# A blockwise triangular inverse on one core: the transpose updated by products, or made by PE transposes

### Which function is being tuned?

```python
a_mat = jnp.einsum("bhnid,bhnjd->bhnij", k_beta, k) * decay_strict
eye = jnp.eye(CHUNK, dtype=jnp.float32)
t_inv = lax.linalg.triangular_solve(eye + a_mat, jnp.broadcast_to(eye, a_mat.shape),
                                    left_side=True, lower=True)
u = t_inv @ (v * beta[..., None])
w = t_inv @ (k_beta * jnp.exp(g)[..., None])
```

### What does the change do?

Each level now updates `gy` alone by products. For the first five levels `gx` is made from the updated `gy`: four PE transposes into the PSUM banks 2 and 3, which held the products before, and an ACT copy from there. PE transposes step `g - 2` at the end of its turn `g`, and ACT copies it behind its copy of step `g`'s `gp`. The DVE's subtraction into `gx` is gone, and `xy_done` counts one update a step.

```diff
-        updated = lambda g: 2 * g if g <= N_LEVEL - TT else N_LEVEL - TT + g
 ...
@@ PE, level_first
                     pe.wait_ge(lv_done, g + 1)
-                    if g < TT:
-                        pe.wait_ge(x0_done, c + 1)
-                    else:
-                        pe.wait_ge(xy_done, updated(g - TT + 1))
+                    pe.wait_ge(x0_done, g + 1)
@@ PE, level_second
                     if g >= 2:
-                        pe.wait_ge(xy_done, updated(g - 1))
+                        pe.wait_ge(xy_done, g - 1)
                     for h in range(GH):
-                        if g < N_LEVEL - TT:
-                            pe.matmul(PS[:, 2 + g % 2, hs(h)], gy[:, c, hs(h)], gp[:, c, hs(h)], start=True, stop=True)
                         mm = pe.matmul(PS[:, 4 + g % 2, hs(h)], gp[:, c, hs(h)], gy[:, c, hs(h)], start=True, stop=True)
                     mm.then_inc(xx_ready, 1)
+
+                def turned_back(g):
+
+                    c = g % TT
+                    pe.wait_ge(xy_done, g + 1)
+                    if g >= 2:
+                        pe.wait_ge(x0_done, TT + g - 1)
+                    for h in range(GH):
+                        mm = pe.transpose(PS[:, 2 + g % 2, hs(h)], gy[:, c, hs(h)], cc("ident"))
+                    mm.then_inc(x0_ready, 1)
@@ PE, the loop over steps
                     if g:
                         level_second(g - 1)
+                    if 2 <= g < G - TT + 2:
+                        turned_back(g - 2)
@@ PE, behind the loop
-                    pe.wait_ge(xy_done, updated(G - TT + c + 1))
+                    pe.wait_ge(xy_done, G - TT + c + 1)
                     if c == 0:
-                        pe.wait_ge(x0_done, TT)
+                        pe.wait_ge(x0_done, G)
@@ ACT, the loop over steps
                     act.activation(gp[:, g % TT, :], bank(g % 2), ACT.Copy).then_inc(lp_done, 1)
+                    if 2 <= g < N_LEVEL - TT + 2:
+                        act.wait_ge(x0_ready, TT + g - 1)
+                        act.activation(gx[:, (g - 2) % TT, :], bank(2 + g % 2), ACT.Copy).then_inc(x0_done, 1)
@@ DVE, the loop over steps
                     if g >= TT:
-                        dve.wait_ge(xy_done, updated(g - TT + 1))
-                    if g < N_LEVEL - TT:
-                        dve.tensor_tensor(gx[:, c, :], gx[:, c, :], bank(2 + g % 2), ALU.subtract).then_inc(xy_done, 1)
+                        dve.wait_ge(xy_done, g - TT + 1)
                     dve.tensor_tensor(gy[:, c, :], gy[:, c, :], bank(4 + g % 2), ALU.subtract).then_inc(xy_done, 1)
```

More of the change, by code:

```diff
@@ L980, in _ @@
                 pe.wait_ge(w_lo_done, n + 14)
-                pe.wait_ge(xy_done, updated(G))
+                pe.wait_ge(xy_done, G)
                 pe.wait_ge(u_done, TT)
```

### Where does the old version spend its time?

The page is one execution under the profiler, slowest core; times in us unless marked ns, Lnnn a source line. Parts: engine busy times, 40 slices in busy tenths (PEclk is TensorE's granted clock), DMA queues, the critical chain, the costliest instruction groups (busy, mean ns, idle before and its releaser), DMA issues.

```text
span 2381.4 us, 25486 instructions
## 1 busy us (share of the span) xinstructions
PE 2264.1 (95%) x9824; PEld 1763.5 (74%) x9824; DVE 1154.4 (48%) x1443; ACT 721.4 (30%) x907; POOL 29.5 (1%) x60
## 2 busy tenths in 40 slices
PE   6999999999899999999989999999899887999996
PEld 4868687786588888678868888877668865878875
DVE  7645353535677233344543323367577755422424
ACT  3221121213333122222233312245554324322311
POOL 0000000000000000000000000000000000000000
PEclk7999999999999999999999999999799999999998
DMA  7132322223376222222222232222101001232221
GB/s 308 71 120 88 119 88 87 102 70 119 107 286 243 104 88 89 88 88 88 88 82 95 88 105 89 88 104 89 36 18 36 19 21 68 88 106 89 88 96 45
DMA packets 32748, 231.88 MB, mean 97 GB/s; under 512 B 3760, under 2 KB 4016, under 8 KB 5552
## 3 DMA queue, kind: packets, MB, share of 16 engines
q1 hardware_dynamic: 23904, 171.98, 20.4%
q0 software_dynamic: 6912, 50.33, 5.5%
q10 hardware_dynamic: 1872, 8.73, 1.0%
HBM read 228.93 MB, written 2.10 MB: 97 GB/s over the span
## 4 chain that ended last, share of the span: by engine, by line
PE 89%; DVE 7%; ACT 2%; issue 1%; DMA 1%; DVEq 0%; POOL 0%; ACTq 0%; POOLq 0%
PE PS L470 26%; PE PS L471 25%; PE PS L472 25%; PE PS L593 3%; PE PS L584 2%; PE PS L819 1%; DVE rv L1587 1%; PE PS L934 1%; PE PS L847 1%; DVE cv L1940 1%; PE PS L946 1%; DMA ada_raw<-ada 1%; DVE w_lo L1484 1%; PE PS L945 1%; PE PS L779 1%
## 5 line engine op out<-in xcount | busy, mean ns | idle before, releaser
L1484 DVE TENSOR_TENSOR w_lo<-raw,w_hi 128x2048 fp32r<-128x2048 f32 x162 | 371.0, 2290 | 684.0 <-ACT w_hi L1058 683.9
L470 PE MATMUL PS<-act_hi,w_hi 128*128 128x512 f32 x1632 | 656.4, 402 | 40.7 <-DVE act_lo L1497 23.4
L471 PE MATMUL PS<-act_lo,w_hi 128*128 128x512 f32 x1632 | 649.5, 398 | 0.0
L472 PE MATMUL PS<-act_hi,w_lo 128*128 128x512 f32 x1632 | 648.9, 398 | 0.0
L1058 ACT ACTIVATE w_hi<-raw 128x2048 fp32r<-128x2048 f32 x162 | 310.1, 1915 | 1104.2 <-PE PS L472 1095.1
L470 PEld LDWEIGHTS PS<-act_hi,w_hi 128*128 128x128 f32 x1632 | 309.3, 190 | 123.7 <-issue 36.1
L471 PEld LDWEIGHTS PS<-act_lo,w_hi 128*128 128x128 f32 x1632 | 309.4, 190 | 76.3 <-issue 2.2
L472 PEld LDWEIGHTS PS<-act_hi,w_lo 128*128 128x128 f32 x1632 | 308.9, 189 | 75.9
L470 PE MATMUL PS<-hid_hi,w_hi 128*128 128x512 f32 (+1 forms) x672 | 266.1, 396 | 0.9 <-ACT sg L1445 0.9
L472 PE MATMUL PS<-hid_hi,w_lo 128*128 128x512 f32 (+1 forms) x672 | 265.5, 395 | 0.0
L471 PE MATMUL PS<-hid_lo,w_hi 128*128 128x512 f32 (+1 forms) x672 | 265.5, 395 | 0.0
(11 more groups left out here) (358 smaller groups left out, 2274.2 us busy)
## 6 DMA issues: line engine op xcount, KB each, us to landing
raw<-slabs SPq DMA_DIRECT2D x162, 1024.0 KB, 4.7
ada_raw<-ada POOLq DMA_DIRECT2D x44, 1024.0 KB, 5.1
early_raw<-ada POOLq DMA_DIRECT2D x4, 1024.0 KB, 21.3
toep<-decay ACTq DMA_DIRECT2D x5, 768.0 KB, 4.2
x<-x_t ACTq DMA_DIRECT2D x1, 2048.0 KB, 9.7
out_t<-x SPq DMA_DIRECT2D x4, 512.0 KB, 2.6
rs<-ctx_t ACTq DMA_DIRECT2D x1, 1024.0 KB, 14.2
con<-consts ACTq DMA_DIRECT2D x1, 642.0 KB, 3.8
```

The lines of the kernel that those rows point to most:

```text
L470: pe.matmul(o, w[0], a[0], start=first, stop=False)
L471: pe.matmul(o, w[0], a[1], start=False, stop=False)
L472: return pe.matmul(o, w[1], a[0], start=False, stop=last)
L1484: dve.tensor_tensor(w_lo[:, k % 2, :], raw[:, k % 2, :], w_hi[:, k % 2, :].bitcast(F32), ALU.subtract).then_inc(w_lo_done, 1)
```

### How long did it take before?

| | |
|---|---|
| median of 3 runs | 2381.33 us (2378.72 to 2381.5) |
| the profiled execution, own time | 2383.04 us |
| its span | 2381.4 us |
| PE busy | 2264.1 us (95%) |
| DVE busy | 1154.4 us (48%) |
| ACT busy | 721.4 us (30%) |
| chain that ended last: PE, DVE, ACT | 89%, 7%, 2% |

### What did the forecast say?

The prediction took TensorE's order of work to set the pace where the change acts: 9.2 us gained on PE, less 0.7 us for ACT, 8.5 us in sum, giving 2372.8 us, range 2368.5 to 2378.0.

### Did it help?

Run time stayed within half a per cent, down by 0.4%.

The changed kernel takes 2372.56 us (median of 5, 2370.68 to 2374.08) against 2381.5 us (median of 5, 2378.72 to 2386.42): the ratio is 0.996, with a 95% interval of 0.9948 to 0.9973. The profiled execution spans 2370.3 us.

The account below looks back on a forecast made before the run.

Parts of the forecast that it names:

- The transposes' cost: Level loop on PE: in twenty of 24 steps four transposes cost about 0.43 us, replacing four products of 0.89 us.
- The sum behind the 2.68: PE's old level-loop step: first product's eight passes, 0.89 us, plus eight update pairs of 0.22 us, given as 2.68 us.
- The DVE off the path, PE's whole 9.2 us on it: Level loop: PE's saving, 20 x (0.89 - 0.43) = 9.2 us, counts whole; DVE's twenty lost subtractions of 0.69 us count nothing.
- The mask waits stay: Level loop: PE's waits on the DVE's level mask, 5.6 us in all, come mostly from long DVE work and remain.
- ACT falling behind, 0.7 us: Level loop: 0.7 us taken off the gain for ACT being late where it also loads tables or splits slabs.
- the rival that had ACT late in each of the twenty steps: ACT delivers gp behind the new copy; PE waits 0.60 us a step, 12 us against 9.2, about 2384 us; slower: 0.08.
- 8.5 were forecast: Net gain from the level loop: 9.2 us of PE passes less 0.7 us for ACT, 8.5 us in sum.

### Why the time came out as forecast, and where the reasoning did not hold

**The main cause.** PE has less to do in twenty of the 24 steps of the loop, and it waits less. A step cost PE 2.68 us before and 2.22 us after, because four transposes that move PE on by 0.44 us stand where four products took 0.89: 20 x 0.46 = 9.2 us. PE's waits for the level mask `lv`, which the DVE makes, fell from 5.6 to 3.5 us. These two are 11.3 of the 11.9 us by which the loop got shorter, from 72.7 to 60.8 us between the first product and the last update of `gy`; the rest is not traced. In the loop the relief of the DVE is a condition of it: with its subtractions put back, and PE's shorter steps kept, the loop took 68.5 us, up to 3.4 us of which is a fall of the clock in that trace. With PE's passes put back, and the DVE still relieved, it took 66.7 us, and with both put back 68.2.

How much each relief brings without the other is not settled. Counted from the loop with both put back, taking away the DVE's subtractions brings 1.5 us, taking away PE's passes none (3.1 us at most, if the clock's share is taken off), and both together 7.4. The device times say otherwise: with both put back the kernel took 2381.91 us, without the DVE's extra work 2376.88, and without PE's 2375.88, so that each relief brings 5 to 6 us by itself. The loops are one execution each, the one with both put back among the fastest three of ten, and the device times hold a part behind the loop that differed by up to 4.9 us between traces.

**The transposes' cost: right.** It was forecast that four transposes cost PE 0.43 us in place of 0.89; they cost 0.44, and the step went from 2.68 to 2.22 us (forecast as 2.24). The sum behind the 2.68 was written as 0.89 + 8 x 0.22, which makes 2.65; the step's length in the trace is 2.68. A transpose's record lasts 273 ns, and yet the next begins after 0.11 us. The Trainium skill's TensorE: Matmul & The Clock Gate (Part 4: PE-mode transpose) tells of about 275 ns for one 128x128 bf16 transpose within a kernel; the f32 records here are as long, but in a row the step from one to the next sets the cost, and that is less than half.

**The DVE off the path, PE's whole 9.2 us on it: the step that failed.** The forecast put the whole gain down to PE's passes and counted the DVE's lost subtractions as off the path. The passes were worth their 9 us of PE's own time, but not of the loop's: with them put back the loop grew by 5.9 us, since PE's waits for the mask fell from 3.5 to 1.3 us with the longer step. And the DVE did not stay off the path. Before, it was close behind PE's pace: four operations start 0.60 us apart, so they took 2.40 us of a step of 2.68, and the DVE waited for PE in sixteen steps, 10.0 us in all:

```profile
DVE gx L2080 <- PE PS L946: 10.0, 16, 2.1
```

At PE's new step of 2.22 us a DVE with four operations is the slower of the two: with its subtraction put back it ran without idle time at 2.39 us a step, PE's waits for the mask rose to 6.0 us, and the kernel took 2375.88 us. What was overlooked is that in such steps PE's shorter step arrives in full only because the same change takes one of the DVE's four operations away.

**"The mask waits stay": wrong, by a few microseconds.** It was forecast that PE's 5.6 us of waiting for the level mask would remain, as the long DVE pieces behind it remain. They fell to 3.5 us. The long pieces did remain: behind each of the two splits of a weight slab, 2.28 us of DVE work, PE waited 1.94 us before and 1.53 us after. But the DVE does its work in order, and the mask stands behind an update that waits for PE: released after eight passes of the updates instead of sixteen, the DVE is done sooner and brings less of each long piece to PE. With nothing changed in the kernel before but the order of the products and one release, these two waits fell from 1.94 to 1.50 us each, all waits for the mask from 5.6 to 4.2, and the loop went from 72.7 to 70.0 us; the device time, 2379.76 us against 2381.69, shows no clear change (ratio 0.9982 to 1.0001). With the whole work of both engines put back into the changed kernel the waits were 2.8 us and the loop was 4.5 us shorter than the old; the 1.8 us between the two were not settled. So three things moved the waits: the earlier release and the missing subtraction made them shorter, and PE's shorter step made them longer again.

**ACT falling behind, 0.7 us: about right.** PE waited for ACT's `gp`, its copy of the level's first product, once, 0.4 us, where ACT loads its function tables; the rival that had ACT late in each of the twenty steps (2384 us) did not come about, since ACT still idled for PE's first product and transposes, 5.1 and 9.8 us.

**What made the total fit.** The loop gave 11.9 us where 8.5 were forecast, and in the profiled execution 2.85 us were lost again in the next stage, where PE ran for some microseconds at 0.50 of its clock after an idle time of 2.10 us; the difference of the medians is 8.9 us. With the idle time there filled by products that nobody uses, the stage kept the full clock and the kernel took 2369.77 us, beside a kernel before of 2384.29. So the forecast total of 2372.8 us met the measured 2372.56 in part by luck: two things that it did not count, the shorter waits for the mask and the fall of the clock, stand against each other. How often the stage loses its clock over many executions was not measured.

### What carries over to other kernels?

Before a saving on the engine that paces a loop is counted in full, add up what the next engine does in one turn, from start to start and not by the length of its records: where its turn is longer than the new step, the saving arrives only as far as that engine is relieved too. Waits for another engine's long pieces are not a fixed sum either; a shorter step hides less of them, and an earlier start hides more. Where one engine waits for the product of another and carries its next input behind that wait, releasing it after the first half of the products is worth a try: it shortened the loop by 2.7 us in one trace without taking any work away, though the device time did not show it clearly. A small difference is better read from the stage than from the total, as a stage behind it can gain or lose as much by its clock, and from more than one execution of it.

### What was not expected of the hardware?

An f32 transpose of 128x128 moves PE on by 0.11 us, while an f32 product of the same size has two records and takes 0.22 us. On the DVE a subtraction or a mask of 128x512 has a record of 0.68 to 0.69 us, but the next operation starts 0.60 us after it where nothing is waited for. The same idle time of PE, 2.1 us, was followed by a granted clock of 0.50 in one place and left it at 1.00 in another: in the changed kernel it fell behind 2.10 us of waiting for the DVE, in the kernel before it did not behind 2.11 at the same place of the program, nor with PE's work, the DVE's or both put back (2.10 to 2.11 us). In the loop with the DVE's work put back it fell behind both of two waits of 2.11 us. The Trainium skill's TensorE: Matmul & The Clock Gate (Part 1: The HAM clock gate) names two states, half rate and full; the stretches at 0.50 and 1.00 here agree. With four transposes in each of twenty steps the granted clock stayed at 1.00 from 1824 us to the loop's end.
